# First stage of a transformer block: load order, modulation buffers and what is carried into the next stage

## Chip, core and metric

The kernel runs on one core of one Trainium2 chip. The metric is the device time of one launch in microseconds (us); the time shown for a kernel is the median of its runs.

## The reference

One layer of a block over 128 prompt tokens and 1024 sample tokens, width 1024, all fp32. Each stream has its own modulation vectors, computed from a conditioning vector:

```
mod = silu(c) @ w_ada + b_ada          # 6 vectors of 1024: sh1, sc1, g1, sh2, sc2, g2
xs  = x_sample + grid_pos_embed
hn  = rmsnorm(x, norm1) * (1 + sc1) + sh1
z   = hn @ w_in                        # q, k, v, o, 16 gates per token, xr, gr
h_ml = mlstm_bidir(q, k, v, gates)     # matrix-memory recurrence, both directions
y_rg = rglru(conv(xr)) ...             # gated linear recurrence, both directions
x   = x + g1 * (concat(y_ml, y_rg) @ w_out)
x   = x + g2 * moe(rmsnorm(x, norm2) * (1 + sc2) + sh2)   # 64 experts + 1 shared
```

The first stage computes `hn` (transposed, features on partitions) and the 16 gate rows; only sh1 and sc1 are needed for that.

## The kernel before

The program is a row of five stages, each in a block of its own: norm1 (`stage_norm1`), RG-LRU (`stage_rglru`), mLSTM, routing, experts. At the end of a block all engines meet before the next block begins, so nothing of a later stage runs earlier than that. Inside a block each engine has its instructions in an order written out by hand, and semaphores tie the engines together. DMA queues are those of SP (SyncE), POOL (GpSimd) and ACT; a queue's transfers start in the order in which they are asked for.

The first stage handles NT = 9 token tiles of 128 tokens and FIRST_MODS = 4 modulation groups of 512 columns of `w_ada` (2 MB each). For a tile t:

- `position(t)` (tiles 1 to 8): PE makes the row part of the position embedding by one matmul into one of two banks (L303), DVE adds it and the column part to the tile (L438, L439);
- `root(t)` on ACT: sum of squares (L380) and square root (L382); `norm(t)` on DVE: reciprocal and `hn` = x times it (L443, L446), into one of two `hn` buffers;
- `turn(t)` on PE: eight transposes of 128x128 into two of four ring banks (L325); ACT copies the two banks into `hnT` (L402).

PE does `turn(t)` and then `position(t + 3)`; DVE does `norm(t)` and then `position(t + 3)`.

`modulation(j)` on PE multiplies the two conditioning columns by one group of `w_ada` (L312, then the bias by L315) in one ring bank; ACT copies the two halves into a row (L396, L398); `columns(j)` turns the row into columns (L335), from which DVE makes scale and shift (L453, L454). Once all tiles are turned, ACT and DVE apply them to the eight feature rows of `hnT` (`modulate`, L387 and L461; ACT rows 0, 1, 4, DVE the other five). PE then makes the 16 gate rows (L361); ACT drains them to `g16` (L414), and SP moves them to four partitions by four DMAs (L280).

The order of the work is this list, and SP asks for the loads in the order `LOADS`:

```
LOADS = ([("x", t) for t in (0, 1, 2, 3)] + [("mod", 0)] + [("x", t) for t in (4, 5, 6)] + [("mod", 1)] +
         [("x", t) for t in (7, 8)] + [("mod", 2), ("mod", 3)])
seq = ([("turn", t) for t in (0, 1)] + [("mod", 0)] + [("turn", t) for t in (2, 3, 4)] + [("mod", 1)] +
       [("turn", t) for t in (5, 6)] + [("mod", 2)] + [("turn", t) for t in (7, 8)] + [("mod", 3)])
```

There are NA_BUFS = 2 buffers for `w_ada` groups, so the third is asked for when the first has been summed, the fourth when the second has. After the fourth SP asks for the weights of RG-LRU: `wg[0]`, eight loads of the block-diagonal `bd` (256-byte rows, once POOL has set `bd` to zero), `wg[1]`. POOL's queue takes the position rows, then 22 small loads (L288; 17 of them put single 4-byte elements on partitions by a transposed view), and, once the last turn is done, the nine stores of the tiles to scratch memory (L293), for which it waits before the block ends.

RG-LRU begins on PE with `xr(0)` (L584: 48 matmuls, first eight of them, each in two parts, over 128 columns), for which `bd` and `wg[0]` must be there, and `modulation(0)` of its own groups (L615); POOL sets two tiles to zero and asks for these groups (L552); DVE computes a few small coefficients, reads the moved gate rows (L794, `s_gates`) and then does the convolution of tile 0 (L803, L805), for which PE's `gates_of` waits.

Of the kernel before, what the change touches and what calls it, by code (L numbers as in the profile page):

```python
# [18 lines left out]
P = 128  # L19
D = 1024  # L20
KT = D // P
# [22 lines left out]
NA_BUFS = 2  # L44
NFIN = 4
ROUTE_AT = 20480
# [71 lines left out]

def small_loads(a, m):

    loads = [
        (m.cst[:, :], a["consts"][:, 0:C_TAB]),
        (m.n1c[:, :], feat(a["norm1"][0])),
        (m.mlnc[:, :], feat(a["mlstm_norm"][0])),
        (m.rgnc[:, :], feat(a["rg_norm"][0])),
        (m.convb[:, :], feat(a["rg_conv_b"][0])),
        (m.m0[:, :], a["state_mlstm_m"][0, 0].rearrange("d h -> h d")),
        (m.wgate[:, :, :], a["w_in"][0].rearrange("(k p) n -> p k n", p=P)[:, :, GC:GC + 16]),
    ]
# [70 lines left out]
def stage_norm1(nc, a, m):  # L200

    with ExitStack() as ctx:
# [5 lines left out]
        mrow = [sb(f"mrow{j}", [2, 512]) for j in range(NG)]  # L208
        cct = sb("cct", [P, 2, KT])
        sc_col, sh_col = sb("scale1", [P, KT, 2]), sb("shift1", [P, KT, 2])  # L210
        m.n1c = sb("n1c", [P, KT])
        m.wgate = sb("wgate", [P, KT, 16])
        m.cc = sb("cc", [P, 2, KT])
        pick_row, posr = m.yT[0:16, 1, 0:D], m.yT[0:16, 2, 0:512]
        posc = m.yT[:, 2, 512:1024]

# [3 lines left out]
        g16 = m.yT[32:48, 0, :]  # L220
        ss, rs = sb("ss1", [P, NT]), sb("rs1", [P, NT])
        s_ada = [sem(f"ld_ada{j}") for j in range(NA)]
        s_bada, s_x1, s_pos = sem("ld_bada"), sem("st_x1"), sem("ld_pos")
        s_x = [sem(f"ld_x{j}") for j in range(NG)]
        pick_set, pos_in, gate_sums = (sem(n) for n in ("pick_set", "pos_in", "gate_sums"))
        s_cc, s_cst, bd_zero = sem("ld_cc"), sem("ld_consts"), sem("bd_zeroed")
        ring_banks, pos_banks, gate_bank, col_banks = m.banks[0:4], m.banks[6:8], m.banks[4], [m.banks[5], m.banks[7]]
        GS = N // 3
        e_cc, silu_c = sem("exp_cc"), sem("silu_c")
        full, free = sem("full1"), sem("free1")  # L230
        mod_row, cols_in, cols_ready, gates_out = (sem(n) for n in ("mod_row", "mod_columns_in", "mod_columns_ready", "gates_copied"))
# [5 lines left out]
        m.ld_all = 16 * (len(small) - 1)  # L237

        MODS = [0, 2, 1, 3]
        BY_ACT, BY_DVE = (0, 1, 4), (2, 3, 5, 6, 7)  # L240
        GROUP = [[0, 1], [2, 3], [4, 5, 6], [7, 8]]
        group = {t: g for g, tiles in enumerate(GROUP) for t in tiles}
        LOADS = ([("x", t) for t in (0, 1, 2, 3)] + [("mod", 0)] + [("x", t) for t in (4, 5, 6)] + [("mod", 1)] +
                 [("x", t) for t in (7, 8)] + [("mod", 2), ("mod", 3)])
        seq = ([("turn", t) for t in (0, 1)] + [("mod", 0)] + [("turn", t) for t in (2, 3, 4)] + [("mod", 1)] +
               [("turn", t) for t in (5, 6)] + [("mod", 2)] + [("turn", t) for t in (7, 8)] + [("mod", 3)])
        COLUMNS = {("turn", 5): [0], ("turn", 6): [1], ("mod", 3): [2, 3]}
        jobs_before, n = {}, 0
        for item in seq:
            jobs_before[item] = n  # L250
            n += 2 if item[0] == "turn" else 1
        turned = jobs_before["turn", NT - 1] + 2
        total = n
# [4 lines left out]
        def _(sp):  # L258
            sp.dma_start(small[0][0], small[0][1]).then_inc(s_cst, 16)
            for kind, j in LOADS:  # L260
                if kind == "x":
                    src = a["x_prompt"][0] if j == 0 else a["x_sample"][0, (j - 1) * P:j * P, :]
                    sp.dma_start(x[j][:, :], src).then_inc(s_x[group[j]], 16)
                    continue
# [13 lines left out]
            sp.wait_ge(gates_out, 3)  # L278
            for g in range(4):
                sp.dma_start(m.g4[:, g, :], g16[4 * g:4 * g + 4, :]).then_inc(m.s_gates, 16)  # L280

        @block.gpsimd
        def _(pool):
# [3 lines left out]
            for dst, src in small[1:]:  # L287
                pool.dma_start(dst, src, allow_slow_non_contiguous=True).then_inc(m.ld, 16)  # L288
            pool.memset(m.bd[:, :, :, :, :], 0.0).then_inc(bd_zero, 1)
            pool.wait_ge(full, total - 1)  # L290
            for t in range(NT):
                pool.wait_ge(x_pos, t + 1)
                pool.dma_start(m.x1[t * P:(t + 1) * P, :], x[t][:, :]).then_inc(s_x1, 16)  # L293
            pool.wait_ge(s_x1, 16 * NT)

        @block.tensor
        def _(pe):
# [7 lines left out]
            def modulation(j):  # L305

                bank = ring.fill()
                pe.wait_ge(s_ada[j % NA], 16 * (j // NA + 1))
                out = [bank[32 * q:32 * q + 2, 0:256] for q in range(2)]
                for k in range(KT):  # L310
                    for q in range(2):
                        pe.matmul(out[q], m.ccs[:, k, :], wada[j % NA][:, k, 256 * q:256 * (q + 1)], start=(k == 0), stop=False)  # L312
                g = MODS[j]
                for q in range(2):
                    mm = pe.matmul(out[q], m.ones[0:1, 0:2], bada[:, g * 512 + 256 * q:g * 512 + 256 * (q + 1)], start=False, stop=True)  # L315
                ring.filled(mm)
# [11 lines left out]
            def columns(j):  # L328

                pe.wait_ge(mod_row, j + 1)  # L330
                pe.wait_ge(free, jobs_before["mod", j] + 1)
                if j == 2:
                    pe.wait_ge(x_pos, NT)
# [8 lines left out]
            pe.wait_ge(silu_c, 1)  # L342
            pe.wait_ge(s_bada, 16)
            for kind, t in seq:
                if kind == "mod":
                    modulation(t)
                else:
                    turn(t)
                    if t + 3 < NT:
                        position(t + 3)  # L350
                for j in COLUMNS.get((kind, t), ()):
                    columns(j)

            pe.wait_ge(m.ld, m.ld_all)
            for k in range(KT):
# [4 lines left out]
                for j in range(3):  # L360
                    mm = pe.matmul(gate_bank[32 * j:32 * j + 16, 0:GS], m.wgate[:, k, :], m.hnT[:, k, j * GS:(j + 1) * GS],  # L361
                                   start=(k == 0), stop=(k == KT - 1))
            mm.then_inc(gate_sums, 1)

        @block.scalar
        def _(act):
# [16 lines left out]

            def modulate(k):
# [8 lines left out]
            for kind, t in seq:  # L393
                if kind == "mod":
                    bank = ring.drain()
                    act.activation(mrow[t][:, 0:256], bank[0:2, 0:256], ACT.Copy).then_inc(mod_row, 1)  # L396
                    act.wait_ge(mod_row, t + 1)
                    ring.drained(act.activation(mrow[t][:, 256:512], bank[32:34, 0:256], ACT.Copy))  # L398
                else:
                    for half in range(2):  # L400
                        bank = ring.drain()
# [1960 lines left out]
```

## Time and profile before

| | |
|---|---|
| median of 3 runs | 2094.5 us (2089.73 to 2096.52) |
| span of the profiled execution | 2099.6 us, slowest (only) core |
| device time of that execution | not given beside its span |
| PE busy | 1917.9 us (91%) |
| DVE, ACT, POOL busy | 1238.3, 1088.3, 711.9 us |
| first stage, start to the first work of RG-LRU | 0 to 88.7 us |

One execution is taken apart by the hardware profiler. Busy time is counted by engine; PEld is the weight load that runs beside PE. A row of the timeline gives start, duration, engine, line, output and input tile; in brackets the engine's idle time ahead of it and what ended that. PEclk is the granted TensorE clock as a share of the full one. Lines (L303) are those of the kernel.

### The profile page before, as it was taken

The page shows a single profiled execution, that of the slowest core. Times are in us where ns is not written, and L with a number is a line of the kernel's source. Part 1 is how long each engine was busy: PE and PEld are TensorE (multiplying, and loading weights), DVE is VectorE, ACT ScalarE, POOL GpSimd, SP SyncE. Part 2 cuts the span into 40 slices and gives each one's busy share as a digit, 9 for nine tenths or more (in the row PEclk, how much of TensorE's full clock was granted, in tenths as well). Part 3 has the DMA queues.
Part 4 walks back from the last instruction along what each step waited for, and adds up shares of the span by engine and source line. Part 5 has one row for each costly group of instructions (what it writes and reads, how often), then busy time and mean ns, then how long its engine had stood idle before and what let it go on. Part 6 is the DMA issues. An engine that isn't in the chain of part 4 may idle for free.

```text
span 2099.6 us, 31390 instructions
## 1 busy us (share of the span) xinstructions
PE 1917.9 (91%) x8795; PEld 1334.1 (64%) x8796; DVE 1238.3 (59%) x1750; ACT 1088.3 (52%) x1550; POOL 711.9 (34%) x745
## 2 busy tenths in 40 slices
PE   5887998999998997799999999999999999999980
PEld 2343444899897454566777767666777777666650
DVE  3366447432778578775556665555556655555546
ACT  3354545432234333556666666566666666565552
POOL 3211000000013025543546533345656663334331
PEclk8898999999999999799999999999999999999995
DMA  7832200333104225338967997866688787887865
GB/s 231 273 124 98 81 21 20 105 117 91 11 1 162 80 96 180 122 125 266 318 186 222 312 341 243 267 196 154 192 260 257 242 270 280 290 284 239 294 195 186
DMA packets 118668, 390.10 MB, mean 186 GB/s; under 512 B 28110, under 2 KB 52686, under 8 KB 93646
## 3 DMA queue, kind: packets, MB, share of 16 engines
q1 hardware_dynamic: 74348, 276.95, 36.1%
q0 software_dynamic: 43968, 112.34, 21.2%
q8 instruction: 36, 0.59, 0.1%
q14 instruction: 26, 0.21, 0.0%
q10 hardware_dynamic: 290, 0.02, 0.0%
HBM read 346.03 MB, written 79.88 MB: 203 GB/s over the span
## 4 chain that ended last, share of the span: by engine, by line
PE 26%; DMA 24%; issue 4%; DVE 3%; POOL 1%; ACT 1%; POOLq 1%; ACTq 0%; DVEq 0%; SPq 0%
DMA yacc_scratch<-y,idx_s 23%; PE bank L1963 14%; PE bank L1986 9%; PE bank L1950 2%; POOL slot_table L1900 1%; DVE wupl L2139 1%; PE bank L1970 1%; DVE big L2232 1%; DMA xg<-hn_scratch,idx_g 1%; DVE big L2224 0%; DVE xTl L2148 0%; ACT wuph L2063 0%; DVE y L2223 0%; DMA y<-yacc_scratch 0%; DMA shared<-slot_table 0%
## 5 line engine op out<-in xcount | busy, mean ns | idle before, releaser
L2139 DVE TENSOR_TENSOR wupl<-big,wuph 128x2048 fp32r<-128x2048 f32 x230 | 516.9, 2289 | 458.8 <-ACT wuph L2063 458.7
L2063 ACT ACTIVATE wuph<-big 128x2048 fp32r (+1 forms) x230 | 428.3, 1917 | 12.0 <-issue 6.3
L1986 PE MATMUL bank<-w,hT 128*128 (+1 forms) x912 | 410.8, 593 | 2.1 <-ACT hT L2048 1.4
L1963 PE MATMUL bank<-wuph,xTh 128*128 128x512 f32 x912 | 367.3, 403 | 14.4 <-DVE xTl L2148 14.1
L1963 PE MATMUL bank<-wuph,xTl 128*128 128x512 f32 x912 | 359.7, 394 | 0.0
L1963 PE MATMUL bank<-wupl,xTh 128*128 128x512 f32 x912 | 358.7, 393 | 0.0
L1892 POOL DMA_INDIRECT yacc_scratch<-y,idx_s x105 | 205.0, 1952 | 443.3 <-issue 408.0
L1986 PEld LDWEIGHTS bank<-w,hT 128*128 128x128 f32 x912 | 164.5, 190 | 166.7 <-issue 166.5
L2053 ACT ACTIVATE y<-bank 128x512 f32<-128x512 f32 x114 | 68.1, 597 | 293.7 <-PE bank L1986 234.1
L1963 PEld LDWEIGHTS bank<-wuph,xTh 128*128 128x128 f32 x912 | 173.5, 190 | 50.9 <-issue 11.7
L1963 PEld LDWEIGHTS bank<-wuph,xTl 128*128 128x128 f32 x912 | 172.5, 189 | 36.9
L1963 PEld LDWEIGHTS bank<-wupl,xTh 128*128 128x128 f32 x912 | 173.0, 190 | 33.8
L1877 POOL DMA_INDIRECT xg<-hn_scratch,idx_g x108 | 142.2, 1317 | 116.5 <-issue 98.8
L1857 POOL COPY idx_s<-shared 128x1 int32 x105 | 149.2, 1420 | 1.4 <-issue 0.6
L2148 DVE TENSOR_TENSOR xTl<-bank,xTh 128x512 fp32r<-128x512 f32 x230 | 147.5, 684 | 2.4 <-ACT xTh L2038 2.4
L1857 POOL COPY idx_g<-shared 128x1 int32 x108 | 146.1, 1353 | 5.0 <-issue 5.0
L1950 PEld LDWEIGHTS bank<-cst,xg 128*128 128x128 f32 x920 | 121.5, 192 | 20.2 <-issue 5.4
L1950 PE MATMUL bank<-cst,xg 128*128 128x128 f32 x920 | 123.1, 278 | 9.5 <-PEq L1476 5.3
L1382 PE MATMUL bank<-big,yT 128*128 128x512 f32 x288 | 127.4, 596 | 1.7 <-PEq L901 1.7
L2037 ACT ACTIVATE xTh<-bank 128x512 fp32r<-128x512 f32 x115 | 68.8, 598 | 55.6 <-PE bank L1950 55.6
L1382 PEld LDWEIGHTS bank<-big,yT 128*128 128x128 f32 x288 | 53.6, 191 | 62.9 <-issue 62.9
L2044 ACT ACTIVATE hs<-bank 128x256 f32<-128x256 f32 x114 | 43.8, 384 | 89.8 <-PE bank L1963 89.6
(353 smaller groups left out, 2708.0 us busy)
## 6 DMA issues: line engine op xcount, KB each, us to landing
big<-in_exp_w SPq DMA_DIRECT2D x128, 1024.0 KB, 8.7
w<-in_exp_w SPq DMA_DIRECT2D x64, 1024.0 KB, 8.1
wada<-in_w_ada POOLq DMA_DIRECT2D x16, 1024.0 KB, 6.2
wg<-in_w_in SPq DMA_DIRECT2D x14, 1024.0 KB, 5.4
wada<-in_w_ada SPq DMA_DIRECT2D x4, 2048.0 KB, 14.4
big<-in_w_in SPq DMA_DIRECT2D x8, 1024.0 KB, 5.4
x<-x_scratch SPq DMA_DIRECT2D x9, 512.0 KB, 4.1
x_scratch<-x SPq DMA_DIRECT2D x9, 512.0 KB, 2.6
```

The source lines that it names most:

```text
L1382: mm = pe.matmul(m.banks[2 + 2 * (t % 2) + half][:, :], m.yT[:, k, t * P:(t + 1) * P], m.wo[:, k, half * 512:(half + 1) * 512], start=(k = ...
L1857: pool.tensor_copy(dst[:, :], m.slots[:, bass.ds(c, 1), 0:1].rearrange("p c w -> p (c w)")).then_inc(listed, 1)
L1877: pool.indirect_dma_start(xg[j][:, :], None, m.hn2, bass.IndirectOffsetOnAxis(ap=idx_g[j][:, :], axis=0), bounds_check=N - 1, oob_is_err=F ...
L1892: pool.indirect_dma_start(m.yacc, bass.IndirectOffsetOnAxis(ap=idx_s[j][:, :], axis=0), y[j][:, :], None, compute_op=ALU.add, bounds_check ...
L1950: mm = pe.transpose(banks[k // 4][:, (k % 4) * P:(k % 4 + 1) * P], xg[j][:, k:D:KT], m.ident)
L1963: mm = pe.matmul(b_up[j][:, :], x[:, k, :], w[:, :, k, :], start=(k == 0 and i == 0), stop=(k == KT - 1 and i == 2))
L1986: mm = pe.matmul(b_down[half][:, :], hT[:, i, :], w2[:, at, i, half * 512:(half + 1) * 512].rearrange("p s n -> p (s n)"), start=(i == 0), ...
L2037: act.activation(xT[j][0][:, 0:4, :], banks[0][:, :].rearrange("p (k n) -> p k n", k=4), ACT.Copy)
L2053: act.activation(y[j][:, 0:512], b_down[0][:, :], ACT.Copy)
L2063: act.activation(part13(wup[j][0], half), raw13(e % WSLOT, half), ACT.Copy).then_inc(w_high, 1)
L2139: dve.tensor_tensor(part13(wup[j][1], half), raw13(e % WSLOT, half), part13(wup[j][0], half).bitcast(F32), ALU.subtract).then_inc(w_low, 1)
L2148: ins = dve.tensor_tensor(xT[j][1][:, 4 * i:4 * i + 4, :], banks[i][:, :].rearrange("p (k n) -> p k n", k=4), xT[j][0][:, 4 * i:4 * i + 4, ...
```

## The change

The first stage gets a third `w_ada` buffer (48 KB a partition for the three); `mrow` and `wgate` move into the tile `spare`, and the small parameters into one tile `par`. They are now loaded by POOL as 68 rows of 512 bytes (nine loads ahead of the other five small ones), turned by one PE transpose, and copied by DVE. SP asks for all nine token tiles first and then for the groups 0, 1, 2, and for 3 when group 0 is summed. PE does `position(t + 3)` ahead of `turn(t)`; the sums of groups 0 and 1 come in halves of 4 of 8 steps behind turns 4 to 7, in a bank of their own; groups 2 and 3 follow after turn 8. ACT gives feature row 1 to DVE. POOL's nine stores start when group 3 has landed, and nobody waits for them in this stage. ACT's drain of the gate rows and SP's four moves become the first work of RG-LRU; there POOL (ahead of its weight loads) and DVE (ahead of L794) wait for the nine stores.

```diff
-NA_BUFS = 2
+NA_BUFS = 3
...
+    return [
+        ("n1c", KT, rows(a["norm1"][0])),
...
+        ("convw", 4 * RT, both(a["rg_conv_w"][0])),
+    ]
...
-        BY_ACT, BY_DVE = (0, 1, 4), (2, 3, 5, 6, 7)
...
+        BY_ACT, BY_DVE = (0, 4), (1, 2, 3, 5, 6, 7)
+        HALF_BEHIND = {4: (0, 0), 5: (0, 1), 6: (1, 0), 7: (1, 1)}
...
-            for kind, j in LOADS:
...
+            for t in range(NT):
+                src = a["x_prompt"][0] if t == 0 else a["x_sample"][0, (t - 1) * P:t * P, :]
+                sp.dma_start(x[t][:, :], src).then_inc(s_x[(t + 1) // 2], 16)
+            for j in range(NG):
                 if j >= NA:
-                    sp.wait_ge(full, jobs_before["mod", j - NA] + 1)
+                    sp.wait_ge(mod_sum, j - NA + 1)
...
-            sp.wait_ge(gates_out, 3)
-            for g in range(4):
-                sp.dma_start(m.g4[:, g, :], g16[4 * g:4 * g + 4, :]).then_inc(m.s_gates, 16)
...
+            for _, n, src in params:
+                pool.dma_start(prow[at:at + n, :], src).then_inc(s_par, 16)
+                at += n
...
-            pool.wait_ge(full, total - 1)
+            pool.wait_ge(s_ada[(NG - 1) % NA], 16 * ((NG - 1) // NA + 1))
             for t in range(NT):
                 pool.wait_ge(x_pos, t + 1)
-                pool.dma_start(m.x1[t * P:(t + 1) * P, :], x[t][:, :]).then_inc(s_x1, 16)
-            pool.wait_ge(s_x1, 16 * NT)
+                pool.dma_start(m.x1[t * P:(t + 1) * P, :], x[t][:, :]).then_inc(m.s_x1, 16)
...
+            def modulation(j, half):
+                out = [mod_bank[32 * q:32 * q + 2, 0:256] for q in range(2)]
+                if half == 0:
+                    pe.wait_ge(s_ada[j % NA], 16 * (j // NA + 1))
+                    if j >= 1:
+                        pe.wait_ge(mod_row, 2 * j)
+                for k in range(4 * half, 4 * half + 4):
...
+            pe.wait_ge(s_par, 16 * len(params))
+            pe.transpose(col_banks[0][:, PAR_AT:PAR_AT + NPAR], prow, m.ident[0:NPAR, 0:NPAR]).then_inc(pos_in, 1)
+            for t in range(NT):
+                if t + 3 < NT:
+                    position(t + 3)
+                turn(t)
+                if t in HALF_BEHIND:
+                    j, half = HALF_BEHIND[t]
+                    if (j, half) == (0, 0):
+                        pe.wait_ge(silu_c, 1)
+                        pe.wait_ge(s_bada, 16)
+                    modulation(j, half)
+            for half in range(2):
+                modulation(2, half)
+            pe.wait_ge(par_ready, 1)
+            columns(0)
+            columns(1)
+            for half in range(2):
+                modulation(3, half)
+            pe.wait_ge(x_pos, NT)
+            columns(2)
+            columns(3)
...
             mm.then_inc(gate_sums, 1)
+            pe.wait_ge(gate_sums, 1)
...
+            mod_copies(2)
+            act.wait_ge(free, 2 * NT)
+            act.wait_ge(cols_ready, 1)
+            modulate(0)
+            mod_copies(3)
+            act.wait_ge(cols_ready, 2)
+            modulate(4)
...
+            dve.wait_ge(pos_in, NT)
+            dve.tensor_copy(m.par[:, :], col_banks[0][:, PAR_AT:PAR_AT + NPAR]).then_inc(par_ready, 1)
...
+                if g == 2:
+                    sp.wait_ge(gates_out, 3)
+                    for q in range(4):
+                        sp.dma_start(m.g4[:, q, :], g16[4 * q:4 * q + 4, :]).then_inc(m.s_gates, 16)
...
             pool.memset(rows[:, :, :], 0.0).then_inc(zeroed, 1)
+            pool.wait_ge(m.s_x1, 16 * NT)
...
+            for j in range(3):
+                act.activation(g16[:, j * GATE_SPAN:(j + 1) * GATE_SPAN], m.gate_bank[32 * j:32 * j + 16, 0:GATE_SPAN], ACT.Identity,
+                               bias=m.gbias[32 * j:32 * j + 16, 0:1]).then_inc(gates_out, 1)
...
-            link(dve.tensor_scalar(hb_g[:, :, :, :], m.bgate[:, :, :, :], 0.5, None, ALU.mult))
+            for k in range(2):
+                link(dve.tensor_scalar(hb_g[:, k, :, :], m.bgate[k], 0.5, None, ALU.mult))
...
             dve.wait_ge(m.s_gates, 64)
+            dve.wait_ge(m.s_x1, 16 * NT)
```

## Rows read from the trace of the kernel before

**Rows 1.** Page, span and chain of waits by engine.

```profile
span 2099.6 us, 31390 instructions
...
PE 26%; DMA 24%; issue 4%; DVE 3%; POOL 1%; ACT 1%; POOLq 1%; ACTq 0%; DVEq 0%; SPq 0%
```

**Rows 2.** Waits, first stage: waiter <- releaser: us, times, longest.

```profile
DVE x L438 <- PE bank L303: 18.4, 4, 6.2
```

**Rows 3.** Timeline, one tile's round: start, us, engine, line, tiles [idle before <-releaser].

```profile
17.93 1.94 PE L325 MATMUL bank<-cst,hn 128*128 128x128 f32 x8 [3.61 <-DVE hn L446]
...
24.31 1.97 PE L325 MATMUL bank<-cst,hn 128*128 128x128 f32 x8 [2.44 <-DVE hn L446]
...
25.46 0.60 ACT L402 ACTIVATE big<-bank 128x512 f32<-128x512 f32 x1 [0.56 <-PE bank L325]
...
26.20 2.07 PE L303 MATMUL bank<-yT 16*128 16x512 f32 x2
...
28.38 0.69 DVE L438 TENSOR_TENSOR x<-x,bank 128x512 f32<-128x512 f32 x1 [4.13 <-PE bank L303]
...
29.83 1.06 ACT L380 ACTIVATE yT<-x 128x1024 f32<-128x1024 f32 x1 [2.92 <-DVE x L439]
29.91 0.75 DVE L446 TENSOR_SCALAR hn<-x,rs 128x1024 f32<-128x1024 f32 x1
```

**Rows 4.** Timeline, the same operations where PE ran faster, and three sums.

```profile
28.20 5.95 PE L312 MATMUL bank<-wada,ccs 128*2 128x256 f32 x32
...
34.61 1.10 PE L325 MATMUL bank<-cst,hn 128*128 128x128 f32 x8
...
35.64 1.12 PE L303 MATMUL bank<-yT 16*128 16x512 f32 x2
...
68.72 3.62 PE L312 MATMUL bank<-wada,ccs 128*2 128x256 f32 x32
...
72.28 0.59 PE L315 MATMUL bank<-bada,cst 1*2 1x256 f32 x4
```

**Rows 5.** Windows: stretch; its us; PE, PEld, DVE, ACT, POOL busy; PEclk, DMA, GB/s.

```profile
24.00:28.00 4.00, 3.69 (x10) 2.07 (x10) 0.25 (x1) 2.06 (x5) 0.00 (x0) 1.00 1.03 402
...
36.00:40.00 4.00, 1.56 (x8) 0.80 (x7) 2.21 (x4) 2.17 (x6) 0.00 (x0) 0.97 0.96 316
40.00:44.00 4.00, 2.64 (x6) 0.74 (x4) 1.22 (x2) 1.09 (x2) 0.00 (x0) 0.50 0.55 208
...
88.00:92.00 4.00, 3.15 (x15) 3.18 (x16) 3.18 (x2) 1.34 (x2) 3.34 (x3) 0.50 0.52 145
```

**Rows 6.** DMA issues, a small load on POOL's queue: KB each, us to landing.

```profile
n1c<-in_norm POOLq DMA_DIRECT2D x1, 4.0 KB, 7.8
```

**Rows 7.** Timeline, POOL's last small loads.

```profile
15.40 3.42 POOL L288 DMA_DIRECT2D convw<-in_rg_conv_w x4
```

**Rows 8.** DMA totals: 3 to 24 us, 24 to 34 us, queue, kind, packets, MB, 70 to 88.

```profile
DMA packets 2927, 5.64 MB, mean 268 GB/s; under 512 B 1070, under 2 KB 1070, under 8 KB 2926
...
DMA packets 1554, 3.98 MB, mean 398 GB/s; under 512 B 70, under 2 KB 70, under 8 KB 1554
...
q0 software_dynamic: 1296, 4.72, 64.8%
```

**Rows 9.** Timeline, end of the first stage and start of RG-LRU.

```profile
74.66 3.03 DVE L461 TENSOR_SCALAR big<-big,scale,shift 128x128 f32<-128x128 f32 x6
...
76.92 6.40 PE L361 MATMUL bank<-big,wgate 128*16 128x384 f32 x42 [0.59 <-ACT big L387]
...
85.23 2.68 SPq L280 DMA_DIRECT2D yT<-yT  x4
...
88.66 1.06 POOL L545 MEMSET xrp<- 128x1158 f32 x1 [13.96 <-POOLq L202]
...
88.85 18.45 PE L584 MATMUL bank<-big 128*128 128x128 f32 x48 [5.53 <-PEq L202]
...
107.97 0.35 DVE L803 TENSOR_SCALAR rg_xc<-xrp,convw,convb 128x128 f32<-128x128 f32 x1 [9.57 <-ACT xrp L688]
```

More of the change, by code:

```diff
@@ L207, in stage_norm1 @@
         bada = sb("bada", [1, NG * 512])
-        mrow = [sb(f"mrow{j}", [2, 512]) for j in range(NG)]
+        mrow = [m.spare[0:2, P + 512 * j:P + 512 * (j + 1)] for j in range(NG)]
         cct = sb("cct", [P, 2, KT])
         sc_col, sh_col = sb("scale1", [P, KT, 2]), sb("shift1", [P, KT, 2])
-        m.n1c = sb("n1c", [P, KT])
-        m.wgate = sb("wgate", [P, KT, 16])
         m.cc = sb("cc", [P, 2, KT])
@@ L215, in stage_norm1 @@
         posc = m.yT[:, 2, 512:1024]
+        params = rows_of_parameters(a)
+        NPAR = sum(n for _, n, _ in params)
+        prow = m.yT[0:NPAR, 3, 0:P]
         x = [sb(f"x{j}", [P, D]) for j in range(NT - 3)] + [m.yT[:, 4 + j, 0:D] for j in range(3)]
@@ L236, in stage_norm1 @@
         small = small_loads(a, m)
-        m.ld_all = 16 * (len(small) - 1)
+        m.ld_all = 16 * len(small)
         MODS = [0, 2, 1, 3]
-        BY_ACT, BY_DVE = (0, 1, 4), (2, 3, 5, 6, 7)
[L241 to L253, printed above, removed]
+        BY_ACT, BY_DVE = (0, 4), (1, 2, 3, 5, 6, 7)
+        HALF_BEHIND = {4: (0, 0), 5: (0, 1), 6: (1, 0), 7: (1, 1)}
         block = ctx.enter_context(nc.Block())
@@ L303, in position @@
                 pe.matmul(pos_banks[t % 2][:, :], pick_row[:, (t - 1) * P:t * P], posr, start=True, stop=True).then_inc(pos_in, 1)
[L305 to L310, printed above, removed]
+            def modulation(j, half):
[5 more added lines that the diff above has]
+                for k in range(4 * half, 4 * half + 4):
                     for q in range(2):
                         pe.matmul(out[q], m.ccs[:, k, :], wada[j % NA][:, k, 256 * q:256 * (q + 1)], start=(k == 0), stop=False)
[L313 to L316, printed above, removed]
+                if half == 1:
+                    g = MODS[j]
+                    for q in range(2):
+                        mm = pe.matmul(out[q], m.ones[0:1, 0:2], bada[:, g * 512 + 256 * q:g * 512 + 256 * (q + 1)], start=False, stop=True)
+                    mm.then_inc(mod_sum, 1)
             def turn(t):
@@ L341, in _ @@
                 position(t)
[L342 to L352, printed above, removed]
+            pe.wait_ge(s_par, 16 * len(params))
[20 more added lines that the diff above has]
+            columns(3)
             pe.wait_ge(m.ld, m.ld_all)
+            pe.wait_ge(x_pos, NT)
             for k in range(KT):
@@ L382, in root, with mod_copies @@
                 act.activation(rs[:, t:t + 1], ss[:, t:t + 1], ACT.Sqrt, scale=1.0 / D, bias=m.epsc).then_inc(x_root, 1)
+            def mod_copies(j):
+                act.wait_ge(mod_sum, j + 1)
+                for q in range(2):
+                    act.activation(mrow[j][:, 256 * q:256 * (q + 1)], mod_bank[32 * q:32 * q + 2, 0:256], ACT.Copy).then_inc(mod_row, 1)
             def modulate(k):
@@ L392, in _ @@
                 root(t)
[L393 to L394 removed]
+            for t in range(NT):
+                for half in range(2):
                     bank = ring.drain()
[L396 to L401, printed above, removed]
[L402 to L415 removed]
+                    ring.drained(act.activation(m.hnT[:, 4 * half:4 * half + 4, t * P:(t + 1) * P],
+                                                bank[:, :].rearrange("p (k n) -> p k n", k=4), ACT.Copy))
+                if t + 3 < NT:
+                    root(t + 3)
+                if t in HALF_BEHIND and HALF_BEHIND[t][1] == 1:
+                    mod_copies(HALF_BEHIND[t][0])
+            mod_copies(2)
[5 more added lines that the diff above has]
+            modulate(4)
         @block.vector
@@ L444, in norm @@
                 if t >= 2:
-                    dve.wait_ge(full, jobs_before["turn", t - 2] + 2)
+                    dve.wait_ge(full, 2 * (t - 1))
                 dve.tensor_scalar(hn[t % 2][:, :], x[t][:, :], rs[:, t:t + 1], None, ALU.mult).then_inc(x_hn, 1)
@@ L501, in stage_rglru @@
         bada = sb("bada2", [1, 2 * CH])
-        mrow = [m.spare[32:34, 2 * CH * j:2 * CH * (j + 1)] for j in range(2)]
+        mrow = [m.spare[32:34, P + 2 * CH * j:P + 2 * CH * (j + 1)] for j in range(2)]
+        g16 = m.yT[32:48, 0, :]
+        gates_out = sem("gates_copied")
         LATER = ALL_MODS - FIRST_MODS
```

98 lines of the change are left out of this document (43 added, 55 removed).

## Prediction

> **What bounds the kernel now.** I began with the page: a span of 2099.6 us, and a chain of waits whose large shares, PE and the DMA of the experts, lie far behind this change [rows 1]. Every stage ends with a meeting of the engines: RG-LRU's first instructions start together at 88.66 to 88.85 us, though PE had then been idle for 5.53 us [rows 9]. So what the first stage loses or gains passes on whole, and only 0 to about 108 us, where the convolution starts, need be read. The rest is taken as it is.
>
> The table of waits of that stretch has DVE waiting 18.4 us in four waits for the position matmuls of the first tiles alone [rows 2]. One round in the timeline shows why: PE turns a tile (1.97 us), and only then makes the position part of the tile three on (2.07 us); DVE needs it for its adds, the next `norm` stands behind them on DVE, and the next turn needs that `norm` [rows 3]. Four steps on three engines stand in a row: about 6.4 us from turn to turn (17.93 to 24.31), of which PE works 4. No tile is missing: the DMA is not in this loop. Each engine idles, so the second thing to read is PE's speed. The same turn takes 1.10 us and the same position 1.12 us right after a modulation sum, the first sum takes 5.95 us and the last, amid dense work, 3.62 [rows 4]. In the windows the granted clock is 0.50, which is 1.2 GHz, from 40 us, behind a stretch in which PE worked 1.56 of 4 us; but in the window of 24 to 28 us 1.00 is shown beside the long durations [rows 5], so I go by durations.
>
> At the end of the stage PE makes the gate rows until 83.3, ACT drains until 85.2, SP asks for four moves until 87.9, and the meeting follows [rows 9].
>
> **The change part by part.**
>
> *Position ahead of turn.* PE makes position t+3 while DVE norms tile t; the bank was freed two rounds earlier. The loop through PE, DVE and PE is cut. A round is then what its busiest engine needs: PE 4.04 us at the lower level or 2.22 at the upper; DVE two adds of 0.69 and 0.75 plus a reciprocal, about 2.3 [rows 3]; ACT the squares, root and two copies, about 2.8 (1.06, two of 0.60, and 0.5 for two tiny ones that I estimate). What is late next is PE, then ACT.
>
> *PE's whole stage as one sum.* With the loop cut, PE has work nearly all the time. At the upper level: 9 turns of 1.10 = 9.9, 6 positions of 1.12 = 6.7, 4 sums of 3.62 + 0.59 = 16.8, the four column steps with the copy that the last waits for some 2.3, the gate rows 5; together 40.7 us. The lower level is bounded by 9 x 1.97 + 6 x 2.07 + 4 x 7.8 (twice the upper, the first sum's 5.95 being a mixture) + 3 + 10 = 74.3. The gates are the same: 6.40 for 42 of 48 matmuls [rows 9] is a mixture, 7.3 for all, between 5 and 10.
>
> *The start.* PE's first new wait is that for the parameters; behind it in PE's order stand position 3 and every turn. Nine loads on POOL at most 0.86 each (3.42 for four) [rows 7], from 3 us on, are asked for by 8 to 11; one landed 7.8 us after its issue [rows 6]. With 6 to 7.8, an estimate, that gives 14 to 18.6; I take 16, as they are few large rows. One transpose is 0.1. Position 3 precedes turn 0, so turn 0 begins at 18.1, as before (17.93) [rows 3]: nothing won or lost at the start.
>
> *When PE speeds up.* PE is dense from 16 on. Before, the first sum's 5.95 us from 28.20 are 4.7 at twice the last one's pace and 1.3 at its pace [rows 4], so durations became short at about 32.9, 8.6 us behind PE's last pause (24.31 [rows 3]). Dense from 16, PE would be there at 25; I take 29, halfway to the time of before. By then 13 of the 74.3 are done; the other 61.3 at 40.7/74.3 are 33.6: the last gate row would be at 62.6. I add 1.8 for pauses: ACT's 2.8 against PE's 2.2 in rounds 2 to 4, and at the end three feature rows on DVE (3.03 for three [rows 9]) behind the last columns, of which PE's first four gate steps hide 2.5. That makes 64.4. Bounds: 61 (level rises at 25, half of the pauses) and 67.
>
> *The loads.* In SP's order 5.4 MB end with the ninth tile, and each group adds 2.1. At 268 GB/s up to 24 us and 398 from then on [rows 8], the tiles are there at 23, groups 0, 1, 2 at 29, 34 and 39.5; wanted at about 34, 41 and 49. Group 3, asked for when group 0 is summed (about 40), needs 5.3 us and a receipt, 47, and is wanted at 54. The third buffer and the halves cost nothing while this cover of 5 us and more stands.
>
> *Parameters and feature rows.* One tiny DVE copy, no more; one feature row more on DVE (1.0 us) lies in the first half, before group 3 is summed.
>
> *Drain, moves and stores carried over.* From PE's last gate row to RG-LRU's start it was 5.4 us; without drain and moves it is one wait and the meeting, 0.8 (87.9 to 88.66) [rows 9]. RG-LRU starts at 65.2 instead of 88.7: 23.5 us won. There the drain (1.8 us on ACT) lies beside DVE's coefficients. Queued behind the moves are DVE's L794 (2.55 us) and then the convolution, which has 9.57 us to spare [rows 9]; the moves stand in SP's queue behind the slot table and `wg[2]`. The nine stores (4.72 MB, 11.9 us at 398 GB/s [rows 8]) run beside the stage's end, from 48 to 60 alone, to 66 with the 2.6 MB of SP's loads; POOL sets two tiles to zero for 3 us first, so its weight requests are hardly later, and `modulation(0)` wants them only behind `xr(0)`.
>
> *RG-LRU's first projection.* It took 18.45 us [rows 9], the first 3.15 us of it at 0.50 behind the idle PE [rows 5]; with PE coming in dense 1.6 of these go, and as much again if the level rose only some us later. I take 2.5; against that up to 5 us if the moves come late (below), of which 1. Net 1.5 won; bounds -5 and +3.2.
>
> Sum: 23.5 + 1.5 = 25.0 of the profiled 2099.6 (no device time is given beside that span; it lies 5.1 over the median). I take the same difference from the median: 2094.5 - 25 = 2069.5, say **2070**; its own range 2061 to 2077.
>
> **Rivals.**
>
> *The queues meet at the join.* Stores, `bd`, `wg[1]`, table, `wg[2]`, moves and POOL's three groups fall into 20 us: some 11 MB, 28 us at 398 GB/s. If `bd` lands 3 us after the meeting, PE starts late by that, and if the moves land more than 13 us after it, each further us delays the convolution. For: before, the stores ran almost alone. Against: `bd` is asked for ahead of them. Price 3 to 10 us: 2075 to 2081, say 2077. The Trainium skill, "DMA: Bandwidth & Descriptors", section "Queues, rings and completion order", says that each DMA engine takes turns between queues packet by packet; by that the 256-byte rows of `bd` would get one turn for each large packet of a store and end only with them, at about 64. No run here shows it yet; it is the form of this rival that I would expect to see.
>
> *The loads become the bound.* If 268 GB/s [rows 8] held throughout, group 2 would land at 47, group 3 at 56; last sum at 61, gates at 67: 2 to 3 us lost, then stores late by 8. 2076. For: rows 8 show a third of the rate gone while POOL's small loads ran. Against: those become 68 rows of 512 bytes, and 398 came as soon as they ended. The Trainium skill, the same page, section "Specifications", gives 512 bytes as the least transfer for full rate, which also speaks against this rival; the 1070 small packets beside 268 GB/s agree.
>
> *PE stays at the lower level.* This is the one that ends slower. With turns, positions and halves spread out by ACT's copies and group waits, PE would keep long durations to the end: 16 + 74.3 = 90.3, plus 0.8, so RG-LRU starts at 91.1, 2.4 us later than before: 2097. It decides if less than about 5 us of PE's work runs at the upper level. For: the level fell at 40 in a spaced stretch [rows 5]. Against: the last sum is short throughout [rows 4]. A half-way form (upper level only from 46 on) gives an end at 70, RG-LRU at 71, about 2077.
>
> **How the numbers follow.** The forecast 0.55; queues at the join 0.16; loads the bound or a late rise of the clock 0.17; PE mostly at the lower level 0.06; something unseen that eats the gain 0.06. All cases but the last two are more than 0.3% (6.3 us, about what a measurement of this kernel can tell from none) below 2094.5: faster 0.88; same 0.08; slower 0.04. The range for 8 in 10 runs from the lower bounds (end at 61 and +3.2: 2064.4, less 4 for the spread of the runs) to a PE that is half slow: 2060 to 2085.
>
> **What would show it.** Turns about 2.5 to 4 us apart instead of 6.4 and no DVE wait of 4 us for L303; turn 0 near 18; PE durations of 1.1 us for a turn by 33; RG-LRU's first matmul at 62 to 68; the last gate row at least 5 us closer to it. A first matmul of RG-LRU later than 75, or a convolution over 19 us behind it, would show the forecast wrong; so would a later stage whose length changes by more than the spread.

## The result and the profile after

The changed kernel takes 2069.51 us (median; 2066.61 to 2074.96), the kernel before beside it 2094.91: ratio 0.9894, interval 0.9871 to 0.9918, so 17 to 27 us less. The forecast was 2070.0. Its profiled execution took 2071.18 us with a span of 2069.4. A repeat gave 2073.08 against 2090.5, ratio 0.992 (0.9896 to 0.9943), 12 to 22 us. The traces narrow this down: the first two stages end at 317.8 us instead of 339.1, 21.3 less, and at 318.4 in the repeat. That is what the change shows by itself. mLSTM and routing stayed within 1.2 us; the expert stage was 9.1 us shorter, but in the fourteen profiles here, all with the same expert stage, it varies from 1232 to 1249 us without regard to the edits. That the first median met the forecast to half a microsecond is therefore partly luck, and two steps of the forecast were wrong.

The page after, against [rows 1]: the chain's shares are nearly the same, the span is 30.2 us shorter, 9 of them in the experts.

```profile
span 2069.4 us, 31383 instructions
...
PE 25%; DMA 25%; issue 4%; DVE 3%; ACT 1%; POOL 1%; POOLq 1%; DVEq 0%; ACTq 0%; SPq 0%
```

The waits of the first 70 us, against [rows 2]: what was 18.4 us in four waits is 7.1 (line numbers have moved: L438 is L447, L303 is L300).

```profile
DVE x L447 <- PE bank L300: 7.1, 4, 3.4
```

The timeline of the rounds, against [rows 3] and [rows 4]: turn 0 at 15.73, turn 1 at 19.63, a round is 3.9 us, and PE goes from position to turn to position without a pause. The turns are long (1.97) all the way to the first half sum (3.58 for half a sum, the long pace), and short (1.10) behind it.

```profile
15.73 1.97 PE L325 MATMUL bank<-cst,hn 128*128 128x128 f32 x8
...
17.63 2.07 PE L300 MATMUL bank<-yT 16*128 16x512 f32 x2
...
19.63 1.97 PE L325 MATMUL bank<-cst,hn 128*128 128x128 f32 x8
...
33.23 3.58 PE L311 MATMUL bank<-wada,ccs 128*2 128x256 f32 x16
...
36.73 1.12 PE L300 MATMUL bank<-yT 16*128 16x512 f32 x2
...
37.78 1.10 PE L325 MATMUL bank<-cst,hn 128*128 128x128 f32 x8
```

The windows after, against [rows 5] and [rows 8] (columns as there): PE never pauses from 16 to 41 us. PEclk shows 1.00 throughout, though durations halve at about 36.7: the first change of the granted clock that the trace records is a rise to 1.00 at 36.7, and ahead of it the column measures nothing. DMA moves 390 GB/s from 16 on and has nothing to do from about 35 to 41, the groups 0 to 2 having landed.

```profile
16.00:24.00 8.00, 8.00 (x22) 4.33 (x22) 4.41 (x9) 5.34 (x11) 0.00 (x0) 1.00 1.04 393
24.00:33.00 9.00, 9.00 (x28) 5.23 (x26) 5.56 (x11) 5.57 (x11) 0.00 (x0) 1.00 1.04 387
33.00:37.00 4.00, 4.00 (x19) 1.17 (x18) 0.76 (x1) 2.00 (x5) 0.00 (x0) 1.00 0.44 160
37.00:41.00 4.00, 4.00 (x30) 1.62 (x29) 2.93 (x6) 2.41 (x5) 0.00 (x0) 1.00 0.01 2
```

The end of the stage and the start of RG-LRU, against [rows 9]: the last gate row ends at 64.24 instead of 83.3 (predicted 64.4), but RG-LRU's first matmul begins at 69.65, still 5.41 us later (0.8 predicted).

```profile
59.55 4.69 PE L370 MATMUL bank<-big,shared 128*16 128x384 f32 x42
...
69.41 1.06 POOL L562 MEMSET xrp<- 128x1158 f32 x1 [14.45 <-POOLq L210]
...
69.65 17.96 PE L602 MATMUL bank<-big 128*128 128x128 f32 x48 [5.41 <-PEq L210]
...
81.06 2.55 DVE L817 SCALAR_TENSOR_TENSOR bb<-yT 4x2304 f32<-4x2304 f32 x1 [4.48 <-DMA yT<-yT]
...
88.28 0.34 DVE L826 TENSOR_SCALAR rg_xc<-xrp,par 128x128 f32<-128x128 f32 x1 [4.68 <-ACT xrp L709]
```

What ends last at the meeting is seen in the view of the line that ends the block (durations in ns, then starts in us): POOL's queue drains (its DRAIN lasts) from 53.4 for 15.7 us, to 69.2; all other engines were there by 64.5. The last line is from the view of the nine stores: the last, issued at 54.3, needs 13.8 us and lands at 68.05, 1.1 us before the drain ends. That 1.1 is the same in all twelve runs whose stage has no written wait for the stores.

```profile
L210 POOLq EVENT_SEMAPHORE  x2: 17/17/17, 69.2 to 69.3; - x2
L210 POOLq DRAIN  x1: 15736/15736/15736, 53.4 to 53.4; - x1
L210 SPq DRAIN  x1: 126/126/126, 54.0 to 54.0; - x1
L210 ACTq DRAIN  x1: 1656/1656/1656, 59.4 to 59.4; - x1
L210 DVEq DRAIN  x1: 3052/3052/3052, 59.4 to 59.4; - x1
L210 PEldq COMPARE_BRANCH  x1: 180/180/180, 64.3 to 64.3; - x1
...
DMA to landing us min/median/max: 5.6/9.4/13.8
```

### The profile page after: what moved, and what is told of

It is laid out like the page before. It is cut to its first block, busy times and chain, and to the rows that moved or that the text cites. A ratio compares the mean times of both kernels' runs of the same rounds, so it can differ in the third digit from the quotient of the medians.

```text
span 2069.4 us, 31383 instructions
## 1 busy us (share of the span) xinstructions
PE 1908.4 (92%) x8796; PEld 1332.9 (64%) x8797; DVE 1238.8 (60%) x1754; ACT 1086.9 (53%) x1548; POOL 706.1 (34%) x738
## 4 chain that ended last, share of the span: by engine, by line
PE 25%; DMA 25%; issue 4%; DVE 3%; ACT 1%; POOL 1%; POOLq 1%; DVEq 0%; ACTq 0%; SPq 0%
DMA yacc_scratch<-y,idx_s 24%; PE bank L1986 14%; PE bank L2009 9%; PE bank L1973 2%; POOL slot_table L1923 1%; DVE wupl L2162 1%; DMA xg<-hn_scratch,idx_g 1%; DVE big L2255 1%; PE bank L1993 1%; DVE xTl L2171 0%; DVE big L2247 0%; DVE y L2246 0%; ACT wuph L2086 0%; DMA shared<-slot_table 0%; DMA y<-yacc_scratch 0%
## 5 line engine op out<-in xcount | busy, mean ns | idle before, releaser
L2086 ACT ACTIVATE wuph<-big 128x2048 fp32r (+1 forms) x230 | 428.4, 1916 | 12.5 <-issue 8.5
L1915 POOL DMA_INDIRECT yacc_scratch<-y,idx_s x105 | 220.2, 2097 | 429.4 <-issue 392.8
L1986 PEld LDWEIGHTS bank<-wuph,xTl 128*128 128x128 f32 x912 | 172.2, 189 | 36.7
L1900 POOL DMA_INDIRECT xg<-hn_scratch,idx_g x108 | 127.0, 1176 | 117.1 <-issue 99.6
L1405 PEld LDWEIGHTS bank<-big,yT 128*128 128x128 f32 x288 | 53.4, 190 | 62.6 <-issue 62.6
```

The costliest lines, as they stand in the source:

```text
L1405: mm = pe.matmul(m.banks[2 + 2 * (t % 2) + half][:, :], m.yT[:, k, t * P:(t + 1) * P], m.wo[:, k, half * 512:(half + 1) * 512], start=(k = ...
L1900: pool.indirect_dma_start(xg[j][:, :], None, m.hn2, bass.IndirectOffsetOnAxis(ap=idx_g[j][:, :], axis=0), bounds_check=N - 1, oob_is_err=F ...
L1915: pool.indirect_dma_start(m.yacc, bass.IndirectOffsetOnAxis(ap=idx_s[j][:, :], axis=0), y[j][:, :], None, compute_op=ALU.add, bounds_check ...
L1986: mm = pe.matmul(b_up[j][:, :], x[:, k, :], w[:, :, k, :], start=(k == 0 and i == 0), stop=(k == KT - 1 and i == 2))
L2086: act.activation(part13(wup[j][0], half), raw13(e % WSLOT, half), ACT.Copy).then_inc(w_high, 1)
```

## The experiments

All times in us. "Gates" is the end of PE's last gate row, "RG-LRU" its first matmul, "stage" the end of the first stage; these come from one profile each. The ratio is to the kernel before run beside it, with its 95% interval.

| kernel | median | ratio | gates | stage | RG-LRU |
|---|---|---|---|---|---|
| before | 2094.91 | | 83.3 | 88.5 | 88.85 |
| changed | 2069.51 | 0.9894 (0.9871, 0.9918) | 64.2 | 69.3 | 69.65 |
| changed, repeat (e11) | 2073.08 | 0.992 (0.9896, 0.9943) | 64.8 | 69.7 | 70.02 |
| before, position first (e5) | 2081.05 | 0.9948 (0.993, 0.9965) | 67.1 | 72.8 | 73.15 |
| turn first (e4) | 2082.62 | 0.9962 (0.9936, 0.9988) | 76.8 | 80.9 | 81.20 |
| two buffers (e7) | 2074.85 | 0.9928 (0.9897, 0.9959) | 67.7 | 75.6 | 75.90 |
| whole sums (e13) | 2077.98 | 0.993 (0.9902, 0.9958) | 66.6 | 72.2 | 72.50 |
| halves from turn 2 (e6) | 2055.51 | 0.9843 (0.9809, 0.9877) | 59.8 | 61.5 | 61.82 |
| the same, repeat (e12) | 2063.91 | 0.9875 (0.985, 0.9899) | 59.6 | 61.6 | 61.87 |
| filler at the start (e8) | 2064.15 | 0.9865 (0.9842, 0.9889) | 59.5 | 62.1 | 62.40 |
| group 0 behind tile 4 (e10) | 2056.22 | 0.9826 (0.98, 0.9851) | 61.5 | 62.4 | 62.67 |
| stores from group 2 (e1) | 2070.3 | 0.9909 (0.9883, 0.9935) | 70.0 | 70.4 | 70.72 |
| drain put back (e3) | 2066.03 | 0.9905 (0.987, 0.9939) | 64.8 | 70.0 | 70.33 |
| both (e3b) | 2078.63 | 0.9941 (0.9916, 0.9965) | 69.1 | 74.4 | 74.66 |

### Which part carries the gain

**Position first, on the kernel before (e5).**

```diff
-                    turn(t)
                     if t + 3 < NT:
                         position(t + 3)
+                    turn(t)
```

> The kernel before, with PE's position(t + 3) put ahead of turn(t) and nothing else. If the cut loop is the main part of the change: rounds of 4 us or less instead of 6.4, the last gate row at 64 to 69 instead of 83.3, RG-LRU at 69 to 75 instead of 88.7, 13 to 20 us faster than before. Rival: with two buffers and the tiles behind the groups in SP's queue, the groups' landing (third about 42, fourth about 55) takes the loop's place; then RG-LRU starts at 80 or later, under 9 us faster.

Gates at 67.1, stage end 72.8: this one exchange is 15.7 of the 19.2 us by which the whole change shortened the first stage. The rival fell: the groups' landing takes the loop's place only in part. The rounds are like those after, at first at the long pace; behind the first sum turns and position matmuls alone stay short from 29.2 to 35.9 (granted clock 1.00, the 2.4 GHz level):

```profile
17.83 1.97 PE L325 MATMUL bank<-cst,hn 128*128 128x128 f32 x8 [1.83 <-DVE hn L446]
19.73 2.07 PE L303 MATMUL bank<-yT 16*128 16x512 f32 x2
21.73 1.97 PE L325 MATMUL bank<-cst,hn 128*128 128x128 f32 x8
...
30.21 1.10 PE L325 MATMUL bank<-cst,hn 128*128 128x128 f32 x8
...
34.90 1.09 PE L325 MATMUL bank<-cst,hn 128*128 128x128 f32 x8
...
73.15 18.00 PE L584 MATMUL bank<-big 128*128 128x128 f32 x48 [6.10 <-PEq L202]
```

The median moved by 9.5 us (7 to 15 by its interval), less than the stage in the trace. The expert stage's spread may lie between; one profile of each kernel does not show it.

**Turn first, in the changed kernel (e4).** The same two lines exchanged back.

> Only PE's order of turn(t) and position(t + 3) is put back, all else as changed. If the cut loop carries the gain of the rounds: turns 0 to 4 come 6.2 to 6.4 us apart again instead of 3.9, the last gate row is 9 to 12 us later (74 to 76), RG-LRU starts at 78 to 82 and the kernel takes 2079 to 2083. Rival: the loads, asked for first, and the halves between the turns carry it; then the rounds stay under 5 us and the time within 4 us of the changed kernel.

Rounds of 6.4 again (15.95, 22.36, 28.77) and the stage end 11.6 later, as expected; only the last gate row, 12.5 later at 76.8, came a little beyond what was said. Two rows of its timeline:

```profile
22.36 1.97 PE L325 MATMUL bank<-cst,hn 128*128 128x128 f32 x8 [2.44 <-DVE hn L455]
...
28.77 1.97 PE L325 MATMUL bank<-cst,hn 128*128 128x128 f32 x8 [2.44 <-DVE hn L455]
```

**Two buffers (e7).**

```diff
-NA_BUFS = 3
+NA_BUFS = 2
```

> Two modulation buffers instead of three, all else as changed. Group 2 is then asked for at 41.2 instead of about 20, needs 8 to 9 us and lands at 50, wanted at 48.4; group 3, asked for at 47.4, lands at 56, wanted at 54; the last gate row comes 2 to 4 us later, the stores start at 56 and POOL drains until 74 to 75. If the third buffer matters by way of the stores: RG-LRU 4 to 6 us later (74 to 76), 2074 to 2076. Rival: the loads are hidden either way, no change within 1.5 us.

PE waits 1.69 us for group 2, its sum is partly long again (5.27), gates 3.4 us later; the stores start at 56.2, 6.1 later, and POOL drains to 75.5, so the stage ends 6.3 later. The third buffer matters, mostly by way of the stores.

**Whole sums (e13).** Groups 0 and 1 summed whole behind turns 5 and 7.

```diff
-        HALF_BEHIND = {4: (0, 0), 5: (0, 1), 6: (1, 0), 7: (1, 1)}
+        HALF_BEHIND = {5: (0, 1), 7: (1, 1)}
...
-                    modulation(j, half)
+                    for half in range(2):
+                        modulation(j, half)
```

> The changed kernel with the sums of groups 0 and 1 whole, behind turns 5 and 7, instead of in halves behind 4 and 5, 6 and 7. PE's work and order of wants hardly change, but the first sum, which shortens PE's durations, begins one round later (37.2 instead of 33.2): two short operations become long ones, last gate row 1 to 3 us later, RG-LRU 1 to 3 us later, 2071. If halves as such mattered (ACT and DVE idle through a whole sum): 4 us or more later.

Gates 2.4, RG-LRU 2.9 us later, as the later start of the first sum (37.76) would have it: the first recorded rise of the clock comes at 41.7 instead of 36.7, and the stores start 2.8 later. Halving as such is worth nothing visible.

### When PE's durations become short

**Halves from turn 2 (e6, e12).**

```diff
-        HALF_BEHIND = {4: (0, 0), 5: (0, 1), 6: (1, 0), 7: (1, 1)}
+        HALF_BEHIND = {2: (0, 0), 3: (0, 1), 4: (1, 0), 5: (1, 1)}
```

> The four half sums come behind turns 2 to 5 instead of 4 to 7, all else as changed. Theory S: turns and position matmuls alone do not shorten PE's durations (20 us of them without a pause did not), the modulation sums do, some 4 us into them; then a turn takes 1.1 us from about 29 us on instead of 36.7, the last gate row is at 60 to 61 instead of 64.2, and as group 3 is asked for 7 us earlier, the stores land earlier too: RG-LRU at 62 to 64, 2063 to 2065. Rival D: durations shorten after a long enough dense stretch of any work, at about 36.7 whatever the order; then the last gate row stays at 64 and the time within 1 us of the changed kernel.

> Half sums behind turns 2 to 5, once more. First stage 61.5 us, 7.8 less than the changed kernel, and 2 us less in the first projection of RG-LRU, to which PE comes after 2.0 us of idleness instead of 5.4: together 9 to 11 us faster than the changed kernel by the traces, 8 to 13 by the medians.

Theory S held: short from within the first half sum (2.61 instead of 3.58 for its 16), the next turn 1.10 at 29.27, 8.5 us sooner than in the changed kernel. Timeline of e6:

```profile
23.78 1.97 PE L325 MATMUL bank<-cst,hn 128*128 128x128 f32 x8
25.68 2.61 PE L311 MATMUL bank<-wada,ccs 128*2 128x256 f32 x16
28.22 1.12 PE L300 MATMUL bank<-yT 16*128 16x512 f32 x2
29.27 1.10 PE L325 MATMUL bank<-cst,hn 128*128 128x128 f32 x8
...
54.47 5.35 PE L370 MATMUL bank<-big,shared 128*16 128x384 f32 x48
...
61.82 15.76 PE L602 MATMUL bank<-big 128*128 128x128 f32 x48 [2.00 <-PEq L210]
```

The last gate row ends 4.4 us sooner, the stage 7.8 (8.1 in the repeat). The second gain is not the clock's alone: as group 0 is summed two turns sooner, group 3 is asked for at 32.8 instead of 41.3, the stores start at 42.5 instead of 50.1, and POOL's drain, which ends the stage here too, ends with them. PE comes to RG-LRU after 2.00 us of idleness, and the first projection takes 15.76 instead of 17.96. This version beats both kernels: run beside the changed kernel's repeat, 2063.91 against 2073.08, 9.2 less.

**Filler at the start (e8), on top of e6.**

```diff
+            pe.wait_ge(s_cst, 16)
+            for _ in range(3):
+                pe.matmul(mod_bank[:, :], m.ident, m.cst[:, 0:512], start=True, stop=True)
             pe.wait_ge(pick_set, 1)
```

> On top of the half sums behind turns 2 to 5: three matmuls of 128x128 by 512 over the constants while PE waits for the position rows (from 5.5 us; their result is not used). Theory S, strict form (turns and positions neither raise the level nor hold it): durations may be short until about 15 us and are long again before the first half sum; last gate row at 59 to 61, time within 1.5 us of the kernel with the half sums moved (2055). Rival H: any dense work holds the level once it is up; then turns take 1.1 us from 13 us on, rounds shrink to about 3 us (ACT), last gate row at 54 to 56, 2050.

The durations came as the strict form says. Behind 5.5 us of filler the four position matmuls take 1.98 (3.75 without), the next position is already slower (1.52), the turn after that is long again, and long it stays to the first half sum; RG-LRU moves by 0.6 us. As the clock changes early here, the column measures the long pace: 0.50, the 1.2 GHz level, from 15.2 to 25 us with PE busy throughout (last row). Half of the strict form is not shown, though: a pause of 0.59 us lies ahead of the fall, and in e5 turns and positions alone held the short durations for 6.7 us, over a pause of 0.36 us.

```profile
4.86 5.49 PE L337 MATMUL bank<-cst 128*128 128x512 f32 x6 [4.86 <-DMA cst<-in_consts]
10.28 1.98 PE L300 MATMUL bank<-yT 16*128 16x512 f32 x4
...
13.05 1.52 PE L300 MATMUL bank<-yT 16*128 16x512 f32 x2
...
19.10 1.97 PE L325 MATMUL bank<-cst,hn 128*128 128x128 f32 x8
...
15.20:25.00 9.80, 9.80 (x30) 5.79 (x32) 6.02 (x12) 6.24 (x14) 0.00 (x0) 0.50 1.03 394
```

The median (2064.15) lies 8.6 over e6's first and within 0.3 of its repeat; the stage times are the ones to go by.

**Group 0 behind tile 4 (e10).** Group 0 asked for behind the fifth tile, halves behind turns 1 to 4.

```diff
-        HALF_BEHIND = {4: (0, 0), 5: (0, 1), 6: (1, 0), 7: (1, 1)}
+        HALF_BEHIND = {1: (0, 0), 2: (0, 1), 3: (1, 0), 4: (1, 1)}
...
+            for kind, j in [("x", t) for t in range(5)] + [("mod", 0)] + [("x", t) for t in range(5, NT)] + [("mod", g) for g in range(1, NG)]:
```

> Half sums behind turns 1 to 4, and group 0 asked for behind the fifth token tile, ahead of the last four. Group 0 lands at 19 to 21. Theory S: the short durations begin at about 24, one round (1.9 us) sooner than with the half sums behind turns 2 to 5; last gate row 57 to 58.5, group 3 asked for 2 to 4 us earlier, POOL's drain to 58 to 60, RG-LRU at 59 to 61 against 61.8, 2052 to 2055. Rival: the last tiles, now behind 2 MB, land after 25 and stall the DVE's adds; RG-LRU at 62 or later.

Short durations came at about 24, as theory S says, but against e6 the stage won nothing, and the median is the same: with sums gone from between the last turns, PE waited 1.42 us for DVE, and turns 6 to 8 were long in part (4.51 for 24 transposes against 3.11 in e6). Group 3, asked for at 29.5 instead of 32.8, landed at 42.6 against 42.2, as the DMA had been moving 372 to 400 GB/s since 16 us; so the stores began no sooner and POOL drained to 62.2. The tiles did not land late; both theories missed what came next.

### What the meeting waits for

**Stores from group 2 (e1).**

```diff
-            pool.wait_ge(s_ada[(NG - 1) % NA], 16 * ((NG - 1) // NA + 1))
+            pool.wait_ge(s_ada[2], 16)
```

> POOL starts the nine stores when group 2 has landed (about 35 us) instead of group 3 (50). Theory A: the stores were not carried over at all; at the end of the stage POOL's queue drains until they have landed (it did so from 53.4 to 69.1), and that holds the meeting 5.4 us behind PE's last gate row. Then RG-LRU's first matmul comes about 1 us behind the last gate row, at 65 instead of 69.65, and the kernel is 4 to 6 us faster than the changed one (2064 to 2066). Rival B: PE needs some 5 us of its own to leave the stage; then the first matmul stays 5.4 us behind the gate rows and the time stays at 2069.5. Both: group 3 lands up to 3 us later and is not waited for.

Half right. POOL's drain ended at 54.3, and RG-LRU's first matmul came 0.74 us behind the last gate row instead of 5.41: theory A. But both theories missed that group 3, asked for at 40.54, now landed only at 56.3, beside the stores; PE waited 3.96 us and its sum was partly long (6.51 against 3.62). Won 4.7 at the meeting and 2.2 in the projection, lost 5.8 ahead of it. The Trainium skill, "DMA: Bandwidth & Descriptors", section "Queues, rings and completion order", says that a DMA engine takes turns between queues packet by packet; the trace agrees from 46 to 51 us, with 349 packets of POOL's queue beside 335 of SP's. That is not all of the 15.8 us that group 3 needs to land here (8.5 in the changed kernel): from 41 to 46 POOL's queue moves 485 packets and SP's none, and why the first packet comes 5.6 us after the request (1.3 in the changed kernel) stays open.

```profile
40.54 0.54 SPq L265 DMA_DIRECT2D wada<-in_w_ada  x1
...
56.39 6.51 PE L311 MATMUL bank<-wada,ccs 128*2 128x256 f32 x32 [3.96 <-DMA wada<-in_w_ada]
...
70.72 15.76 PE L602 MATMUL bank<-big 128*128 128x128 f32 x48 [0.74 <-PEq L210]
```

The drain, then POOL's queue (q0) from 41 to 46 us and both queues from 46 to 51 (SP's is q1; packets, MB, share of 16 engines):

```profile
L210 POOLq DRAIN  x1: 15037/15037/15037, 39.2 to 39.2; - x1
...
q0 software_dynamic: 485, 1.73, 102.0%
...
q0 software_dynamic: 349, 1.29, 66.4%
q1 hardware_dynamic: 335, 0.69, 35.2%
```

**Drain put back (e3), and with the early stores (e3b).** ACT's drain and SP's moves stand at the end of the first stage again and are gone from RG-LRU; in e3b the stores also begin at group 2, as in e1.

```diff
+            sp.wait_ge(gates_out, 3)
+            for q in range(4):
+                sp.dma_start(m.g4[:, q, :], g16[4 * q:4 * q + 4, :]).then_inc(m.s_gates, 16)
...
+            act.wait_ge(m.ld, m.ld_all)
+            act.wait_ge(gate_sums, 1)
+            for j in range(3):
+                act.activation(g16[:, j * GATE_SPAN:(j + 1) * GATE_SPAN], m.gate_bank[32 * j:32 * j + 16, 0:GATE_SPAN], ACT.Identity,
...
-                if g == 2:
-                    sp.wait_ge(gates_out, 3)
...
```

> The drain of the gate rows and SP's four moves go back to the end of the first stage, all else as changed. Theory A (POOL's drain of its stores ends last, at 69.1): drain and moves take 1.8 and 2.7 us from 64.2 and end at about 69, beside it; RG-LRU starts 0 to 0.7 us later, no measurable change. Rival B, and the prediction's step (without drain and moves the join costs 0.8 us): 4 to 5 us later, RG-LRU at 74, 2074.

> Both edits: stores from group 2 on, drain and moves back in the first stage. Theory A: now drain and moves are alone on the path, RG-LRU starts at 69 to 70, 4 to 5 us later than with the early stores alone and equal to the changed kernel. Rival B: 4 to 5 us later than the changed kernel, 74.

With the late stores the carry is worth 0.7 us (70.33 against 69.65; 0.3 against the repeat); with the early ones the pause is 5.52 instead of 0.74, and then it is worth 4. Theory A in both; that RG-LRU's 74.66 falls outside e3b's 69 to 70 is group 3's late landing once more. The pause in e3b (the view ends at 92 us, with 46 of the 48 matmuls):

```profile
71.05 2.68 SPq L279 DMA_DIRECT2D yT<-yT  x4
...
74.66 17.89 PE L606 MATMUL bank<-big 128*128 128x128 f32 x46 [5.52 <-PEq L210]
```

**The repeat (e11)** is in the table.

> The changed kernel once more, unaltered. First stage 69.3 us and RG-LRU 248.5 as before in its profile (21.3 us less than the kernel before in these two stages), mLSTM and routing within 3 us; 19 to 27 us faster by the median. If the 9 us that the profiled expert stage was shorter belonged to the change, it would be 25 to 32 us.

The stages came as expected. The median was 17.4 us lower, a little under the 19 to 27 said. The 9 us of the experts are not counted as the change's: they took 1236.5 us here, but 1248.5 in e8, which has the change too, against 1248.6 in the kernel before.

Stores issued from SP's queue, which might let the stage end before they land, were not tried: tiles of RG-LRU lie in the memory from which the stores still read.

## Why the prediction was right or wrong

**Position ahead of turn: right**, in size too. Rounds of 3.90 (4.04 predicted); taken alone it moves 15.7 us (e5), taken away 11.6 (e4). What ended up late next was PE, at the long pace, as said.

**The start: 2.4 us better than said.** The parameters landed at 12.7, not 16, and PE turned them at 13.2: their issues took 0.50 us each, not up to 0.86. The second tile was no longer waited for, and the first `hn` took 0.75 instead of 1.33. Turn 0 began at 15.73.

**When PE speeds up: wrong.** "Dense from 16, PE would be there at 25; I take 29." Dense work alone did not do it: 20 us of turns and positions without a pause left the durations long, and they became short at 36.7, 3.5 us into the first half sum. The reading of [rows 4] had the clue, the change of pace inside the first sum, and I put it down to the length of the dense stretch. In all runs but e8, which has the filler, the first recorded rise of the clock lies 0.9 to 4.8 us into the first sum, wherever that sum stands: at 24.4 us in e10, 27.2 in e6, 41.7 in e13, 48.4 in e4. What sets a sum apart from turns and positions is not shown. The cost is 7.7 us at the long pace instead of the short: 7.7 x (1 - 40.7/74.3) = 3.5. The start's 2.4 and a pause term that was 0.9 too large (PE's waits from the last half sum on add up to about 0.9, not 1.8) hide it but for some tenths, so the last gate row came at 64.24 against 64.4. That agreement is luck.

**The loads: right, with less cover than said.** Group 3 landed at 49.8, wanted at 53.5 (47 and 54 said). e7 shows what the third buffer is worth: 6.3 us in the stage's end.

**The join: wrong, by 4.6 us.** "Without drain and moves it is one wait and the meeting, 0.8." I read [rows 9] as a chain of drain, moves, meeting, and did not look at what else was at the meeting. POOL leaves the stage only 1.1 us after the last of its nine stores has landed; that wait is no instruction of the kernel, so deleting the explicit one did not carry the stores over. In the kernel before the two chains ended almost together (POOL's queue at 88.2, SP's at 88.5), which hid the second. e1 and e3b show the 0.7 and the 5.5.

**The first projection: 0.5 won, not 2.5**, for the same reason: PE still came in behind 5.41 us of idleness, and its first 4.35 us ran at a granted clock of 0.50, the 1.2 GHz level. Where the pause was 0.7 to 2.9 us (e1, e6, e8, e10, e12), it took 15.76, in e1 at 1.00 from the start; where it was 4.4 us or more, 17.4 to 18.7.

**The rivals.** The queues did meet, but it cost RG-LRU nothing that the rival named. The rows of `bd` took turns with the stores as it expected (SP's queue 690 packets with 0.17 MB, POOL's 608 with 2.21 MB, from 54 to 60 us), but landed at 62.8, ahead of the meeting. The moves landed 11.6 us behind the start, and behind the work on them DVE still waited 4.68 us for ACT before the convolution. The loads were not the bound, at 390 GB/s from 16 on. PE did stay at the long pace, 7.7 us longer than said, but not to the end.

Sum: 23.5 predicted for the first stage, 19.2 measured; 1.5 for RG-LRU, 2.1 measured up to its end (0.5 in the projection; the rest I did not trace). 25.0 said, 21.3 in the traces, within the range of the medians.

## What to carry to other kernels

Look for the one order that ties engines into a ring before buying buffers: exchanging two lines gave four fifths of what the whole rewrite gave in this stage. Before counting on work carried past a meeting, read what every engine's queue does there, the drains too: a store issued by POOL is waited for even when no instruction says so. And place the work behind which PE's durations become short as early as its data allows, above all where a buffer hangs on it: moving the half sums two turns ahead ended PE's work 4.4 us sooner and, through group 3 and the stores, the stage 8.

## What the runs showed that I had not expected

POOL's queue drained 15.7 us, SP's 0.13 us with `wg[1]`, asked for at 52.8, still to land (16.7 us after its issue): the end of a block waited for POOL's transfers and not for SP's. Nor is a written wait the cure: in the kernel before, with the stores landed and waited for, POOL's drain took another 2.76 us.

PE's durations were twice the short ones for 20 us of dense turns and positions, and again behind the filler, where the granted clock is recorded as 0.50. In each trace the first recorded change is a rise to 1.00; the 1.00 that PEclk shows ahead of it is no measurement, so up to there only the durations tell the pace. The 1.00 beside long durations in [rows 5] is of that kind.

The expert stage, the same in all kernels, took 1232 to 1249 us in the profiles, and medians of kernels whose first stages agree within 0.6 us lie up to 9 us apart. That the first explains the second is likely, but one profile of each does not show it.
